# Second mixer's input projection as three products of rounded high and low parts

### What does this kernel compute?

```python
def odd_mixer(u, positions, w_in, ...):
    z = u @ w_in                 # 256 x 1024 times 1024 x 3072
    q, k, v = split(z, 3)        # 1024 columns each
    q, k = rms_norm per group of 64, then rotary
    ...                          # differential attention, output product
```

### Which lines change?

Each half of a slab (512 of the 1024 rows) is rounded by a ScalarE copy into an fp32r buffer (`odd_high`), and VectorE writes the slab's remainder, as fp32r, over the slab (`low`). The transposed tokens are split in the same way into `xT_high` and `odd_xT_low`. Each unit is the sum of high x high, low x high and high x low. A half slab is used for both token tiles before the next one. The ten later splits of weights are placed among the other work of ScalarE and VectorE; the sixth to twelfth low part are made before, between and after the norms and rotations of q and k. The scratch of the norm moves, and the load of two mask rows waits for the last unit.

```diff
+ODD_HIGH = (12672, 2048) + (10624, 16872, 12672) * 3 + (10624,)
...
+            full(pool, U["odd_in"][-1])
             load("chunk_loaded", od_qT[64:66, :], A["chunk_mask"][0])
...
+            def odd_in(n):
+
+                _, w_low, w_high = odd_part(n)
+                units, half = U["odd_in"][n // 2 * 2:n // 2 * 2 + 2], n % 2
+                pe.wait_ge(sem("odd_high"), n + 1)
+                for tile, u in enumerate(units):
+                    ts = slice(tile * P, (tile + 1) * P)
+                    if half == 0:
+                        claim(u)
+                    if n < 2:
+                        drained(pe, U["turn.mix1"][2 * tile + half])
+                    for k in range(4):
+                        mm(banks[u.bank][:, :], xT_high[:, 4 * half + k, ts], w_high[:, k, :],
+                           start=(half == k == 0), stop=False)
+                        mm(banks[u.bank][:, :], odd_xT_low[:, 4 * half + k, ts], w_high[:, k, :], start=False, stop=False)
+                pe.wait_ge(sem("odd_low"), n + 1)
+                for tile, u in enumerate(units):
+                    ts = slice(tile * P, (tile + 1) * P)
+                    for k in range(4):
+                        last = mm(banks[u.bank][:, :], xT_high[:, 4 * half + k, ts], w_low[:, k, :], start=False,
+                                  stop=(half == 1 and k == 3))
...
             turn("turn.mix1", u3, 2)
-            turned("turn.mix1")
-            for i, idx in enumerate(K["odd_in"]):
-                slab_in(idx)
-                project(U["odd_in"][2 * i:2 * i + 2], idx, 512, tokens)
+            for n in range(12):
+                odd_in(n)
...
+            make_odd_high(0)
+            make_odd_high(1)
             tile_stats(h, u_buf)
-            turn("turn.mix1", xT3)
+            turn_high("turn.mix1", (0, 2, 1, 3))
+            for n in (2, 3, 4):
+                make_odd_high(n)
...
+                if 2 <= j < 10 and j % 2 == 0:
+                    make_odd_high(j + 3)
                 copy_out(u, dst[:, j % 2, (j // 2 % 2) * 512:(j // 2 % 2 + 1) * 512], banks[u.bank][:, :])
+                if 2 <= j < 9 and j % 2 == 1:
+                    make_odd_high(j + 3)
                 if j in (3, 7):
                     root(64, 32)
...
-            turn("turn.mix1", xT3)
+            def make_odd_low(*ns):
+
+                for n in ns:
+                    loaded, w_low, w_high = odd_part(n)
+                    dve.wait_ge(sem("odd_high"), n + 1)
+                    v.tensor_tensor(w_low, loaded, w_high.bitcast(F32), ALU.subtract).then_inc(sem("odd_low"), 1)
+
+            turn_low("turn.mix1", odd_xT_low, (0, 2))
+            make_odd_low(0)
+            turn_low("turn.mix1", odd_xT_low, (1, 3), 2)
+            make_odd_low(1, 2, 3, 4)
...
+                if i == 0:
+                    make_odd_low(5)
                 link(group_norm(x, 32, 64, scratch, row(g)))
+                make_odd_low(*((6, 7), (11,))[i])
                 for t in range(NT):
+                    if i == 0 and t == 1:
+                        make_odd_low(8)
                     x4 = x[:, t * D:(t + 1) * D].rearrange("p (g a n) -> p g a n", g=16, a=2)
                     rotate(x4, 16, 1, 32, ang[:, 1, t], ang[:, 0, t], u_buf)
                 tell(v.tensor_copy(stat[:, 165:166], x[:, 0:1]), "odd_qk")
+                if i == 0:
+                    make_odd_low(9, 10)
```

More of the change, by code:

```diff
@@ L56 @@
 LAST_BLOCK = 8
+ODD_HIGH = (12672, 2048) + (10624, 16872, 12672) * 3 + (10624,)
+TURNS = {"turn.mix1": 0, "turn.n2_0": 1, "turn.n2_1": 2}
 LAMBDA_INIT = 0.8 - 0.6 * float(np.exp(-0.3))
@@ L551, in mlp_part_used, with odd_part, odd_part_used @@
                 eng.wait_ge(sem("mlp_out_used"), mlp_out_used(layer, j, half))
+        def odd_part(n):
+            slab, half = K["odd_in"][n // 2], slice(4 * (n % 2), 4 * (n % 2) + 4)
+            return [view_k(slab_ap(slab, x), KD, 512)[:, half, :] for x in (False, True)] + [odd_high[n]]
+        def odd_part_used(eng, n):
+            if n % 2:
+                full(eng, U["odd_in"][n])
+            else:
+                eng.wait_ge(sem("odd_half_used"), n // 2 + 1)
         def short_path(eng, layer):
@@ L621, in build @@
         xT_low = parts_at("xT_low", 9280, 2048).rearrange("p (k s) -> p k s", k=KD)
+        odd_high = [parts_at(f"odd_high{i}", c, 2048).rearrange("p (k n) -> p k n", k=4) for i, c in enumerate(ODD_HIGH)]
+        odd_xT_low = parts_at("odd_xT_low", 14824, 2048).rearrange("p (k s) -> p k s", k=KD)
         mlp_hidden = [parts_at(f"mlp_hidden{i}", c, 2048).rearrange("p (a f s) -> p a f s", a=2, f=4)
@@ L1356, in _ @@
             moe(0)
+            def odd_in(n):
[18 more added lines that the diff above has]
+                                  stop=(half == 1 and k == 3))
+                    if half == 1:
+                        tell(last, u)
+                if half == 0:
+                    last.then_inc(sem("odd_half_used"), 1)
             turn("turn.mix1", u3, 2)
-            turned("turn.mix1")
-            for i, idx in enumerate(K["odd_in"]):
-                slab_in(idx)
-                project(U["odd_in"][2 * i:2 * i + 2], idx, 512, tokens)
+            for n in range(12):
+                odd_in(n)
             pe.wait_ge(sem("odd_qk"), 1)
@@ L1736, in turn, with turn_high @@
                              banks[u.bank][:, :].rearrange("p (k s) -> p k s", k=4))
-            def turn_high(name, layer):
-                for j, u in enumerate(U[name]):
+            def turn_high(name, order=(0, 1, 2, 3)):
+                for j in order:
+                    u = U[name][j]
                     full(act, u)
@@ L1981, in _, with make_odd_high @@
             moe(0)
+            def make_odd_high(n):
+                idx = K["odd_in"][n // 2]
+                if n >= 4:
+                    odd_part_used(act, n - 3 if n > 4 else 0)
+                act.wait_ge(slab_loaded[idx % RING], 16 * (idx // RING + 1))
+                loaded, _, w_high = odd_part(n)
+                act_fn(w_high, loaded, ACT.Copy).then_inc(sem("odd_high"), 1)
+            make_odd_high(0)
+            make_odd_high(1)
             tile_stats(h, u_buf)
-            turn("turn.mix1", xT3)
+            turn_high("turn.mix1", (0, 2, 1, 3))
+            for n in (2, 3, 4):
+                make_odd_high(n)
             act.wait_ge(sem("angles_ready"), 1)
@@ L2065, in _ @@
             tile_stats(h, u_buf)
-            turn_high("turn.n2_0", 0)
+            turn_high("turn.n2_0")
             mlp(0)
@@ L2146, in _ @@
             tile_stats(h, u_buf)
-            turn_high("turn.n2_1", 1)
+            turn_high("turn.n2_1")
             mlp(1)
@@ L2263, in norm_input @@
                 called = [tile_ready() for _ in range(NT)]
-                tmp = [at(12424 + D * t, D) for t in range(NT)]
+                tmp = [at(8200 + D * t, D) for t in range(NT)]
                 for t in range(NT):
@@ L2327, in turn, with turn_low @@
                                         banks[u.bank][:, :].rearrange("p (k s) -> p k s", k=4)), u)
-            def turn_low(name, layer):
-                for j, u in enumerate(U[name]):
-                    dve.wait_ge(sem("turned_high"), 4 * layer + j + 1)
+            def turn_low(name, low, order=(0, 1, 2, 3), first=0):
+                for i, j in enumerate(order):
+                    u = U[name][j]
+                    dve.wait_ge(sem("turned_high"), 4 * TURNS[name] + first + i + 1)
                     c = (slice(None), slice(4 * (j % 2), 4 * (j % 2) + 4), slice((j // 2) * P, (j // 2 + 1) * P))
-                    drain(v.tensor_tensor(xT_low[c], banks[u.bank][:, :].rearrange("p (k s) -> p k s", k=4),
+                    drain(v.tensor_tensor(low[c], banks[u.bank][:, :].rearrange("p (k s) -> p k s", k=4),
                                           xT_high[c].bitcast(F32), ALU.subtract), u)
@@ L3016, in mlp @@
                 return called
-            turn_low("turn.n2_0", 0)
+            turn_low("turn.n2_0", xT_low)
             called = mlp(0)
@@ L3115, in _ @@
             modulated_after("hyena_out", gate_h, scale_h, shift_h, "mod1.pre2")
-            turn_low("turn.n2_1", 1)
+            turn_low("turn.n2_1", xT_low)
             called = mlp(1)
```

### What did one profiled run look like?

One profiled execution on the slowest core, in us unless ns is written; L12 is line 12 of the kernel. 1 busy time (PEld: TensorE's weight loads), 2 busy tenths in 40 slices (PEclk: granted clock), 3 DMA queues, 4 the chain that ended last, 5 costly groups with the idle time before them and its releaser, 6 DMA issues.

```text
span 2459.5 us, 30043 instructions
## 1 busy us (share of the span) xinstructions
PE 2344.1 (95%) x11222; PEld 1737.9 (71%) x11222; DVE 1876.0 (76%) x2192; ACT 1356.9 (55%) x1499; POOL 20.3 (1%) x39
## 2 busy tenths in 40 slices
PE   7999999999998979999999998999999999999998
PEld 6566877777775466777777776556588865845987
DVE  3746999999997554999999998887467755664665
ACT  3234988888886142888888886136433312102332
POOL 0000000000000000000000000000000000000000
PEclk9989999999999988999999999999999999998999
DMA  9213989988897311898889988653165842532460
GB/s 345 107 69 135 376 361 373 383 361 361 361 373 280 139 67 69 350 384 360 362 361 373 382 362 321 211 188 125 49 226 217 299 139 101 200 142 77 181 230 18
DMA packets 115418, 603.67 MB, mean 245 GB/s; under 512 B 5209, under 2 KB 8353, under 8 KB 90557
## 3 DMA queue, kind: packets, MB, share of 16 engines
q1 hardware_dynamic: 111536, 588.83, 61.5%
q0 software_dynamic: 3792, 13.62, 1.6%
HBM read 601.38 MB, written 1.05 MB: 245 GB/s over the span
## 4 chain that ended last, share of the span: by engine, by line
PE 57%; DVE 18%; issue 13%; ACT 9%; DMA 2%; DVEq 1%; SPq 0%; ACTq 0%
PE bank L968 12%; DVE slab_parts L2702 9%; ACT high L1886 6%; PE bank L1273 4%; PE bank L1602 4%; PE bank L1225 3%; PE bank L1094 3%; PE bank L1252 3%; PE bank L1214 2%; PE bank L1531 2%; PE bank L1533 2%; PE bank L1532 2%; PE bank L1512 2%; PE bank L1514 2%; PE bank L1012 2%
## 5 line engine op out<-in xcount | busy, mean ns | idle before, releaser
L2702 DVE TENSOR_TENSOR slab_parts<-ring,high 128x2048 fp32r<-128x2048 f32 x384 | 862.1, 2287 | 34.0 <-ACT high L1886 31.9
L1886 ACT ACTIVATE high<-ring 128x2048 fp32r<-128x2048 f32 x384 | 728.1, 1916 | 40.1 <-PE bank L1225 32.3
L1225 PE MATMUL bank<-high,xT_parts 128*128 128x512 f32 x1024 | 291.8, 406 | 18.1 <-DVE slab_parts L2702 14.2
L1729 ACT ACTIVATE arena<-bank 128x512 f32<-128x512 f32 (+4 forms) x174 | 95.5, 587 | 384.9 <-PE bank L1602 90.4
L1225 PE MATMUL bank<-slab_parts,xT_parts 128*128 128x512 f32 x1024 | 277.4, 392 | 0.0
L968 PE MATMUL bank<-ring,xT 128*128 128x512 f32 (+3 forms) x576 | 242.6, 583 | 6.7 <-ACT xT L1729 4.0
L1225 PEld LDWEIGHTS bank<-high,xT_parts 128*128 128x128 f32 x1024 | 182.9, 188 | 78.1 <-DVE slab_parts L2702 38.7
L1225 PEld LDWEIGHTS bank<-slab_parts,xT_parts 128*128 128x128 f32 x1024 | 192.4, 188 | 45.0
L1892 ACT ACTIVATE arena<-bank 64x512 f32<-64x512 f32 (+2 forms) x352 | 185.1, 535 | 56.6 <-PE bank L1252 51.3
L968 PEld LDWEIGHTS bank<-ring,xT 128*128 128x128 f32 x576 | 112.1, 196 | 134.4 <-issue 125.8
L2375 DVE TENSOR_TENSOR slab_parts<-ring,high 128x2048 fp32r<-128x2048 f32 x64 | 145.7, 2290 | 60.3 <-ACT high L1749 59.8
(11 more groups left out here) (388 smaller groups left out, 3533.8 us busy)
## 6 DMA issues: line engine op xcount, KB each, us to landing
ring<-in_moe_w_gate SPq DMA_DIRECT2D x64, 2048.0 KB, 8.3
ring<-in_moe_w_up SPq DMA_DIRECT2D x64, 2048.0 KB, 9.3
ring<-in_moe_w_down SPq DMA_DIRECT2D x64, 2048.0 KB, 9.1
ring<-in_mlp_w SPq DMA_DIRECT2D x32, 2048.0 KB, 12.7
ring<-in_w_mod SPq DMA_DIRECT2D x24, 2048.0 KB, 8.0
ring<-in_even_w_in SPq DMA_DIRECT2D x7, 2048.0 KB, 21.2
ring<-in_odd_w_in SPq DMA_DIRECT2D x6, 2048.0 KB, 10.1
ring<-in_h_w_in SPq DMA_DIRECT2D x6, 2048.0 KB, 8.3
```

The lines of the kernel that those rows point to most:

```text
L1225: last = mm(dst[:, :], seated2[:, 4 * half + k, e], part_[:, k, :], start=(half == a == k == 0), stop=(half == a == 1 and k == 3))
L1886: act_fn(hi, weight_half(layer, name, half), ACT.Copy).then_inc(sem(f"high{layer}"), 1)
L2702: v.tensor_tensor(low, w, hi.bitcast(F32), ALU.subtract).then_inc(sem(f"low{layer}"), 1)
```

### How fast was the old version?

| | |
|---|---|
| median of 3 runs | 2453.2 us (2452.45 to 2458.16) |
| profiled execution: its time, its span | 2461.33 us, 2459.5 us |
| PE, DVE, ACT busy | 2344.1 (95%), 1876.0 (76%), 1356.9 us (55%) |
| 785 to 795 us: granted PE clock | 0.73 |
| 795 to 875 us: PE busy, granted clock | 80.0 us of 80, 1.00 |
| 795 to 875 us: DVE busy, ACT busy | 37.6 us, 12.4 us |

### What was expected?

TensorE was taken to bound the stage before, VectorE's in-order norms, rotations and low parts after (816 + 38.2 + 16.0 = 870, then about 5 us to attention). Attention 6 us earlier, mostly reaching the end, gave 2447.2 us, range 2442 to 2454.

### What happened to the run time?

About level: a run takes 0.38% less time than it did.

The changed kernel takes 2444.5 us (median of 10 runs, 2442.3 to 2450.6) against 2453.5 us before (10 runs, 2451.2 to 2463.4): ratio 0.9962, 95% interval 0.9950 to 0.9974, 9.0 us less. The range held the time; the likeliest case said 6.3 us less. (In the table of before, ScalarE's busy time from 795 to 875 us is 12.9 us, not 12.4.)

The account below looks back on a forecast made before the run.

Parts of the forecast that it names:

- the likeliest case: Whole kernel: the predicted 2447.2 us, with attention starting near 875 to 876 us, 6 us earlier.
- faster by over 0.3%: Whole kernel: the outcome of a time more than 0.3% below the kernel before; chance 0.38.
- within 0.3%: Whole kernel: the outcome of a time at most 0.3% from the kernel before; chance 0.54.
- TensorE's gain alone: Projection: 288 fp32r products at 0.25 us need 72 us instead of 82.65, alone saving about 10.6 us.
- The chain's terms: VectorE in the projection: 38.2 us of q and k norm and rotation plus 16.0 of seven low parts; k ready at 870.
- the tail to attention: After k is ready: its transposes and half of ScalarE's last copies, about 5 us, until attention starts near 875 to 876.
- The chain's start: Seven low parts start once q units are copied out: four half slabs of 6.0 us after 790.6, plus copies, 816.
- TensorE's waits: Projection: about 4 us for the seventh low part behind q's norm, some 3 us for the twelfth behind k's.
- The strongest way to slower: Roundings wait behind ScalarE's roots, low parts behind roundings, and clock drops; k ready 10 us later gives 2457 us.

### Why was the prediction right on the whole, and short by a third?

The main cause of the measured 9.0 us is the projection's stage, from the end of the first expert stage to attention's first logits: 100.3 to 102.6 us in four traces of the kernel before, 91.9 in both traces of the changed one. What sets that stage has changed hands. Before it was TensorE's f32 products, 82.65 us without a gap, and ScalarE's last copies; now it is VectorE's order of work: five low parts of the weights, the angles on which ScalarE's copies of q wait, then the norms and rotations of q and k with seven low parts in between.

The forecast was 2447.2 us, 6.0 us under the 2453.2 us of the first three runs. The kernel came out 0.38% faster (0.26 to 0.50%), which is the case "faster by over 0.3%" that had a chance of 0.38, and not the likeliest, "within 0.3%", with 0.54.

- TensorE's gain alone was put at 10.6 us, from 0.25 us a product. That was too little: products took 0.233 us, since the 0.25 divided a row's 4.00 us by its 16 products, with the last one's whole length (0.40 us) in it; the distance of starts was 0.240 even there. 288 of them are 67 us, 15.6 less than the f32 ones. With the low parts of the later half slabs left out, products ran in 67 us without a wait. But this term doesn't set the time, as the next point shows.
- That VectorE, not TensorE, would set when attention starts was right, and the runs show it from both sides. With a third of TensorE's products left out the kernel took 2444.2 us, no less than 2444.5 with all of them. With as many products but without the seven low parts it took 2433.2 us, and the stage 85.4 us.
- The chain's terms held: from the first of the seven low parts to k ready 54.2 us were expected (38.2 of norm and rotation, 16.0 of low parts) and 53.6 measured. K was ready at 867.0 instead of 870, and the tail to attention took 5.0 us where 5 to 6 were expected. So attention starts 91.9 us after the expert stage, where the forecast put it at about 94 us.
- The chain's start is the step that the forecast had wrong. It took TensorE's first four half slabs and the copies of q behind them as what the first of the seven low parts waits for, 34.4 us after the end of the expert stage; it came after 33.2 us. With a third of TensorE's products left out, the products of q ended 24.1 us after the expert stage instead of 31.3, and the low part still began after 33.2. What it waits for is ScalarE, whose copies of q come behind the sines of the rotation's angles; ScalarE waited 7.96 us for VectorE's angles, and VectorE made five low parts before them. That the two sums lie 1.2 us apart is luck.
- TensorE's waits were put at 4 and 3 us. They were 1.9 us at the seventh half slab and 1.6 at the twelfth.
- The length before was taken from one trace as 100.3 us. Two of four traces showed 102.6: the granted clock was 0.56 and 0.72 in 790 to 795 us there, 0.97 and 1.00 in the other two, and the f32 products took 84.9 us instead of 82.6. That is the second part of the shortfall, beside the 2 us of the stage itself: on average the stage lost 9.6 us, not 8.4.
- Not seen ahead was the load of the mask rows, which the change moved behind the last product. Its two parts land 6.6 and 9.3 us after their issue instead of 1.9 and 4.2, and it comes within about 1 us of being the last wait. With the later low parts left out it was the last wait, 8.93 us long. A 2 MB slab of expert weights is issued 0.5 us ahead of it, freed by the same last product; that this slows it was not tried. The Trainium skill, in "DMA: Bandwidth & Descriptors", section "Anatomy of one DMA — SWDGE (gpsimd) path", gives a transfer from GpSimd about 2.0 us plus its bytes over 436 GB/s, which for 32 KB would be an estimate of 2.1 us; the quicker load of before agrees (1.9), the slower one (4.2) and both of the changed kernel (6.6 and 9.3) don't, and the measurement decides.
- The strongest way to slower, a chain 10 us longer through roundings that hold up the low parts, did not come: from the first of the seven low parts to k ready VectorE's only waits were 0.39 us, twice, for ScalarE's roots, as before the change, and TensorE waited 0.2 us for roundings.

The two traces differ by 17.9 us, the medians by 9.0. The rest is not the change: attention took 26.2 to 31.4 us and the stretch from the end of the first MLP to the end of the second 457.5 to 462.8 us in traces of the same kernel before, with a granted clock of 0.69 or 0.91 in 20 us of the latter. What makes the clock fall in one execution and not in the next stays open. For the same reason the kernel without the late low parts can't be credited with all of the 11.3 us by which it was faster than the changed one: 6.5 are the stage, and 6.2 behind attention go with a granted clock that stayed at 1.00 where it was 0.62 to 0.69 in the changed kernel.

### What carries over to other kernels?

When a change makes one engine's work shorter by giving work to another, lay out the other engine's program order around it: VectorE's average share was low before (37.6 us of 80), yet its late low parts stood between two norms and took 6.5 us of what TensorE had gained. Its early low parts stood ahead of the angles on which ScalarE's copies of q wait; what moving them would give was not tried, and an estimate is at most 1.9 us, as the last product of q ended only that long before the late low parts began (811.5 and 813.4 us). Time a product by the distance of two starts, not by the length of a row divided by its count. Before reading the difference of two traces as the gain, cut both at the same events and see which stretches differ between executions of the same kernel.

### What did the runs show of the hardware?

An f32 product of 128 x 128 by 128 x 512 took 0.861 us, the same shape in fp32r 0.233 us, so three fp32r products (0.70 us) are cheaper than one f32 product, but only by 19%. A load of 32 KB issued by GpSimd took up to 9.3 us beside a 2 MB load and up to 4.2 us without one, with a load of 512 KB issued behind it both times. TensorE's granted clock of short stretches moved the time of one kernel by several us from execution to execution: attention's first 24 products took 7.50 us in one trace of the kernel before, at a granted clock of 0.50 (1.2 GHz), and 4.17 us in the three others.
